# A two-layer hybrid backbone step: modulation products spread over three stages, and expert sums taken in three bfloat16 parts

## The diff under test

Modulation: between the chunks of `w_in` only part 1 of the layer is left, one quarter behind each of chunks 1 to 4. Part 2 of the layer comes behind the shifted rows, part 0 of the next layer ahead of the RWKV projections (`wdT`, `gdT`). Their quarters and the two halves of `w_out` go through two of the four ring buffers. Normed rows: the transposed rows of group 1 are now scaled and shifted on ScalarE, those of group 0 on VectorE as before. Small loads: the two loads of `c` are issued on SyncE's queue ahead of all else, and ScalarE performs a small SiLU before it waits for them. Experts: the slot weights are found by a one-column product (`weigh`) and multiplied in with the gate; the output of the down product is cut into three bfloat16 parts by ScalarE and VectorE, and added by bfloat16 products with the unweighted one-hot matrix. The core of the diff:

```diff
 def chunk_parts(l, c):
-    parts = [(l, j, q) for j in (1, 2) for q in range(4)] + [(l + 1, 0, q) for q in range(4)] * (l + 1 < LAYERS)
-    return parts[2 * c:2 * c + 2]
+    return [(l, 1, c - 1)] if 1 <= c <= 4 else []
+
+
+def ahead_parts(l):
+    return [(l + 1, 0, q) for q in range(4)] if l + 1 < LAYERS else []
...
-    t += [(("h1", g, n), "V") for g in range(2) for n in range(2)]
...
+    t += [((s, g, c), "V") for g in range(2) for c in range(5) for s in ("zp", "zn")]
+    t += [(("ada", l, 2), "A"), (("decay",), "V")]
+    t += [(("cqT", g), "A") for g in range(2)] + [(("ckvT", b), "A") for b in range(3)] + [(("modT", l, 2), "V")]
...
+    t += [(("ada", l + 1, 0), "A")] if ahead_parts(l) else []
...
+    p += ["uq", "ukv"]
+    spare = [("ada", l, 2, q) for q in range(4)] + [("ada",) + part for part in ahead_parts(l)]
+    spare += [("w_out", n) for n in range(2)]
+    return [(w, i % SLOTS) for i, w in enumerate(p)] + [(w, i % 2) for i, w in enumerate(spare)] + \
+        [("router", 2), ("shared", 3)]
+
...
+            c16 = v3(sm["c16"], 2)
+            for g, src in enumerate((a["c_ctx"].rearrange("(a n) -> a n", a=1), a["c"])):
+                sp.dma_start(c16[:, g, :], src.rearrange("a (p k) -> p (a k)", p=128)).then_inc(c_in, 16)
...
+                for q in range(4):
+                    ada_part(l, 2, q)
...
+                for la, j, q in ahead_parts(l):
+                    ada_part(la, j, q)
...
-                        for eng in "AV":
-                            pe.wait_ge(y_out_e[eng], free)
+                        pe.wait_ge(rest_ready, 2 * free)
...
-                        last = pe.transpose(P[:, tb, 256 + 128 * g:384 + 128 * g], ow[i][:, g, :], ident)
+                        last = mm(P[:, tb, 256 + 128 * g:384 + 128 * g], oh[i][:, g, :], identb, True, True)
                     last.then_inc(t_full, 1)
+
+                def weigh(i, n):
+
+                    for g in range(2):
+                        last = pe.matmul(P[:, gb, 0:1], ow[i][:, g, :], cst("ones")[:, 0:1], start=g == 0, stop=g == 1,
+                                         skip_group_check=True)
+                    last.then_inc(w_full, 1)
...
                 def combine(i, n):
 
-                    for eng in "AV":
-                        pe.wait_ge(y_out_e[eng], n + 1)
+                    pe.wait_ge(lo_ready, 2 * n + 2)
                     pe.nop().then_inc(narrow_turns, 1)
                     for g in range(2):
                         for h in range(2):
-                            last = pe.matmul(P[:, sums[2 * g + h], :], ohT[i][:, g, :],
-                                             yo[i][:, 512 * h:512 * h + 512], start=False, stop=True,
-                                             skip_group_check=True)
+                            for part in (y_hi, y_mid, y_lo):
+                                last = pe.matmul(P[:, sums[2 * g + h], :], ohT[i][:, g, :], part[:, h, :], start=False,
+                                                 stop=True, skip_group_check=True)
                     return last
 
...
+                    if not (final and u == 1):
+                        weigh(1 - u, n + 1)
...
+            act.wait_ge(zeroed, 1)
+            act.activation(sm["rs"][:, 0:1], sm["cT"][:, 4:5], ACT.Silu)
...
+                def columns(which):
+                    for h in range(2):
+                        name = (f"h{which + 1}", 1, h)
+                        b = f(l, name)
+                        for k in range(4):
+                            kk = 4 * h + k
+                            last = act.activation(hT[:, kk, 128:256], b[:, 128 * k:128 * k + 128], ACT.Identity,
+                                                  bias=modT[:, l, 3 * which, kk, 1:2],
+                                                  scale=modT[:, l, 3 * which + 1, kk, 1:2])
+                        done(last, name)
...
-                    act.activation(tT[i], P[:, tb, :], ACT.Copy).then_inc(t_ready, 1)
-
-                def y_half(i, n):
+                    act.activation(ohT[i], v3(P[:, tb, 256:512], 2), ACT.Copy)
+                    act.activation(aeT[i], v3(P[:, tb, 0:256], 2), ACT.Copy).then_inc(t_ready, 1)
+
+                def weights(i, n):
+                    act.wait_ge(w_full, n + 1)
+                    act.activation(slot_w[:, i:i + 1], P[:, gb, 0:1], ACT.Copy).then_inc(w_ready, 1)
+
+                def y_parts(n):
                     act.wait_ge(y_full, n + 1)
-                    act.activation(yo[i][:, 0:512], P[:, xy[0], :], ACT.Copy).then_inc(y_out_e["A"], 1)
+                    for h in range(2):
+                        act.activation(y_hi[:, h, :], P[:, xy[h], :], ACT.Copy).then_inc(hi_ready, 1)
+                    for h in range(2):
+                        act.wait_ge(rest_ready, 2 * n + (h + 1))
+                        act.activation(y_mid[:, h, :], y_rest[:, h, :], ACT.Copy).then_inc(mid_ready, 1)
 
...
-                    for g in range(2):
-                        for h in range(2):
-                            name = (f"h{which + 1}", g, h)
-                            b = f(l, name)
-                            for k in range(4):
-                                kk = 4 * h + k
-                                last = dve.tensor_scalar(hT[:, kk, 128 * g:128 * g + 128], b[:, 128 * k:128 * k + 128],
-                                                         modT[:, l, 3 * which + 1, kk, g:g + 1],
-                                                         modT[:, l, 3 * which, kk, g:g + 1], ALU.mult, ALU.add)
-                            done(last, name)
+                    for h in range(2):
+                        name = (f"h{which + 1}", 0, h)
+                        b = f(l, name)
+                        for k in range(4):
+                            kk = 4 * h + k
+                            last = dve.tensor_scalar(hT[:, kk, 0:128], b[:, 128 * k:128 * k + 128],
+                                                     modT[:, l, 3 * which + 1, kk, 0:1],
+                                                     modT[:, l, 3 * which, kk, 0:1], ALU.mult, ALU.add)
+                        done(last, name)
...
                     dve.wait_ge(silu_e, n + 1)
-                    tt(by_chunk(act_[i]), by_chunk_in(P[:, gb, FF:2 * FF]), by_chunk_in(sg[i]), ALU.mult
-                       ).then_inc(act_done, 1)
-
-                def y_half(i, n):
-                    dve.wait_ge(y_full, n + 1)
-                    dve.tensor_copy(yo[i][:, 512:1024], P[:, xy[1], :]).then_inc(y_out_e["V"], 1)
+                    dve.scalar_tensor_tensor(out=by_chunk(act_[i]), in0=by_chunk_in(P[:, gb, FF:2 * FF]),
+                                             scalar=slot_w[:, i:i + 1], in1=by_chunk_in(sg[i]), op0=ALU.mult,
+                                             op1=ALU.mult).then_inc(act_done, 1)
+
+                def y_parts(n):
+                    for h in range(2):
+                        dve.wait_ge(hi_ready, 2 * n + (h + 1))
+                        tt(y_rest[:, h, :], P[:, xy[h], :], y_hi[:, h, :], ALU.subtract).then_inc(rest_ready, 1)
+                    for h in range(2):
+                        dve.wait_ge(mid_ready, 2 * n + (h + 1))
+                        tt(y_lo[:, h, :], y_rest[:, h, :], y_mid[:, h, :], ALU.subtract).then_inc(lo_ready, 1)
```

More of the change, by code:

```diff
@@ L137, in plan @@
     t += [(("ada", 0, 0), "A"), (("modT", 0, 0), "V")] * (l == 0)
-    t += [(("h1", g, n), "V") for g in range(2) for n in range(2)]
+    t += [(("h1", g, n), "VA"[g]) for g in range(2) for n in range(2)]
     turning = None
@@ L174, in plan @@
     t += [(("out", n, g), "V") for n in range(2) for g in range(2)]
-    t += [(("h2", g, n), "V") for g in range(2) for n in range(2)]
+    t += [(("h2", g, n), "VA"[g]) for g in range(2) for n in range(2)]
     t += [(("route", g), "V") for g in range(2)]
@@ L217, in pieces @@
         p += [("w_in", c)] + [("ada",) + part for part in chunk_parts(l, c)]
-    return p + ["uq", "ukv"] + [("w_out", n) for n in range(2)] + ["router", "shared"]
+    p += ["uq", "ukv"]
[3 more added lines that the diff above has]
+        [("router", 2), ("shared", 3)]
+SLOTS = 4
 PIECES = [pieces(l) for l in range(LAYERS)]
-SLOTS = 4
-assert all(len(p) % SLOTS == 0 for p in PIECES) and EXPERTS % SLOTS == 0
+assert all(p[-12 if ahead_parts(l) else -8][1] == 0 for l, p in enumerate(PIECES))
 def last_tile(piece):
@@ L235, in parts_used, with index_of, held_by @@
     return 3 * (3 * la + j) + q + 1
+def index_of(l, what):
+    return [w for w, _ in PIECES[l]].index(what)
+def held_by(l, i):
+    earlier = [w for w, s in PIECES[l][:i] if s == PIECES[l][i][1]]
+    return earlier[-1] if earlier else None
 def ring_in_at(l, i):
-    return ring_before(l, i % SLOTS) + sum(16 * (1 + (w[0] == "w_in")) for w in PIECES[l][i % SLOTS:i + 1:SLOTS])
+    slot = PIECES[l][i][1]
+    return ring_before(l, slot) + sum(16 * (1 + (w[0] == "w_in")) for w, s in PIECES[l][:i + 1] if s == slot)
 def ring_before(l, s):
```

(108 more changed lines are left out.)

34 lines of the change are left out of this document (9 added, 25 removed).

## What the kernel has to compute

```python
mods = silu(c) @ ada_w + ada_b            # six vectors a layer: sh1, sc1, g1, sh2, sc2, g2
h = rmsnorm(x, norm1) * (1.0 + sc1) + sh1
z = h @ w_in                              # 1024 x 2896
mix = concat(mla(z), gdn(z), rwkv(z))     # gdn: short conv; rwkv: token shift
x = x + g1 * (mix @ w_out)
h = rmsnorm(x, norm2) * (1.0 + sc2) + sh2
# 64 experts, top 8 of sigmoid scores, and one shared expert
x = x + g2 * (sum_e weight_e * swiglu(h[tokens of e], w_gu[e], w_down[e]) + shared(h))
```

## Where the time went without the edit

| what | value |
|---|---|
| median of three runs | 2199.75 us |
| the profiled execution | 2201.21 us, span 2199.4 us |
| busy share of the span | PE 88%, PEld 49%, DVE 29%, ACT 20%, POOL 14% |
| stage 800 to 1000 us (expert pairs, layer 0) | PE busy 200.00 of 200.00 us, granted clock 1.00, DMA share 0.94, 369 GB/s |
| stage 60 to 200 us (`w_in` and shifts, layer 0) | PE busy 109.35 of 140.00 us, granted clock 0.93, DMA share 0.73 |
| stage 200 to 560 us (attention and recurrences, layer 0) | PE busy 296.48 of 360.00 us, granted clock 0.81, DMA share 0.13 |

### One profiled run, no edit

How to read it: one execution, slowest core, us unless ns; L and a number is a source line. 1 busy time by engine, 2 the same in 40 slices (tenths; PEclk the granted TensorE clock), 3 DMA queues, 4 the chain that set the end, 5 groups by cost and what they waited for, 6 DMA issues and landing times.

```text
span 2199.4 us, 34862 instructions
## 1 busy us (share of the span) xinstructions
PE 1935.8 (88%) x14122; PEld 1073.2 (49%) x14122; DVE 644.9 (29%) x1365; ACT 441.5 (20%) x800; POOL 301.2 (14%) x371
## 2 busy tenths in 40 slices
PE   3994978987999999999969867897789999999996
PEld 1343667854444444444434445877444444444442
DVE  1005566434211111111120338546232111111111
ACT  1013443312111111111110234514111111111111
POOL 0001040403840000000000101222068000000000
PEclk9997877798999999999989977869799999999998
DMA  8991000024899999999759400000449999999991
GB/s 324 348 355 42 13 2 3 3 104 172 322 374 360 371 370 369 369 357 374 301 184 366 166 8 8 5 1 3 179 182 384 362 371 371 368 366 363 371 372 70
DMA packets 97126, 518.56 MB, mean 236 GB/s; under 512 B 16256, under 2 KB 22016, under 8 KB 40064
## 3 DMA queue, kind: packets, MB, share of 16 engines
q1 hardware_dynamic: 80736, 505.57, 59.0%
q10 hardware_dynamic: 16288, 11.56, 1.8%
HBM read 515.20 MB, written 1.90 MB: 235 GB/s over the span
## 4 chain that ended last, share of the span: by engine, by line
PE 81%; DVE 10%; ACT 2%; DVEq 2%; issue 2%; ACTq 2%; DMA 1%; PEldq 0%; PEld 0%; SPq 0%
PE P L692 21%; PE P L1204 20%; PE P L1233 11%; PE P L1245 10%; PE P L1187 8%; PE P L892 5%; DVE PR L1700 2%; DVE W L1700 2%; PE P L718 2%; ACTq L1329 1%; PE P L689 1%; DVE hT L1736 1%; DMA ring<-in_w_in 1%; DVE z L1700 1%; DVE ring L1700 1%
## 5 line engine op out<-in xcount | busy, mean ns | idle before, releaser
L1204 PE MATMUL P<-ring,PR 128*64 128x512 f32 x2080 | 457.6, 592 | 3.1 <-DVE PR L2251 3.1
L1204 PEld LDWEIGHTS P<-ring,PR 128*64 128x64 f32 x2080 | 151.4, 137 | 296.5 <-issue 296.5
L692 PE MATMUL P<-ring,hT 128*128 128x512 f32 (+2 forms) x640 | 270.3, 586 | 26.5 <-DVE hT L1736 12.5
L1233 PE MATMUL P<-W,z 128*64 128x512 f32 x1040 | 237.5, 598 | 2.7 <-ACT z L1627 2.7
L1245 PE MATMUL P<-PR,z 128*128 128x512 f32 x520 | 234.1, 593 | 2.5 <-DVE PR L2260 2.5
L692 PEld LDWEIGHTS P<-ring,hT 128*128 128x128 f32 x640 | 126.0, 210 | 168.2 <-issue 141.9
L1700 DVE TENSOR_TENSOR PR<-P,PR 128x256 f32<-128x256 f32 (+1 forms) x111 | 63.6, 588 | 483.3 <-ACT PR L1623 432.1
L1187 PE MATMUL P<-z,PR 128*128 128x128 bf16 x2080 | 178.2, 219 | 0.9 <-DVE z L1700 0.9
L1187 PEld LDWEIGHTS P<-z,PR 128*128 128x128 bf16 x2080 | 135.5, 98 | 53.2 <-issue 53.2
L2260 DVE COPY PR<-P 128x512 f32<-128x512 f32 x65 | 44.9, 691 | 366.4 <-PE P L1233 366.4
L1233 PEld LDWEIGHTS P<-W,z 128*64 128x64 f32 x1040 | 69.5, 136 | 161.1 <-issue 161.1
(11 more groups left out here) (356 smaller groups left out, 2111.7 us busy)
## 6 DMA issues: line engine op xcount, KB each, us to landing
ring<-in_moe_w_gu SPq DMA_DIRECT2D x130, 2048.0 KB, 9.3
W<-in_moe_w_down SPq DMA_DIRECT2D x130, 1024.0 KB, 7.3
ring<-in_ada_w SPq DMA_DIRECT2D x24, 2048.0 KB, 11.8
ring<-in_w_in SPq DMA_DIRECT2D x20, 1024.0 KB, 13.9
ring<-in_w_out SPq DMA_DIRECT2D x4, 2048.0 KB, 9.2
ring<-in_shared_w_gu SPq DMA_DIRECT2D x2, 2048.0 KB, 8.4
ring<-in_w_in SPq DMA_DIRECT2D x4, 672.0 KB, 9.4
PR<-in_gdn_conv ACTq DMA_DIRECT2D x6, 384.0 KB, 12.6
```

Of the source, the lines that this page charges most:

```text
L692: return pe.matmul(out, lhsT, rhs, start=start, stop=stop)
L1204: last = pe.matmul(P[64 * s:64 * s + 64, gb, :], xe[i][:, k, 64 * s:64 * s + 64], v3(ring[s0 + s][:, :], KD)[:, k, :], start=k == 0, stop= ...
L1233: last = pe.matmul(P[64 * s:64 * s + 64, xy[h], :], aeT[i][:, f, 64 * s:64 * s + 64], down[s0 + s][:, f, 512 * h:512 * h + 512], start=f = ...
```

## Timing with the edit

Change in run time: -2.3%.

The changed kernel takes 2147.56 us (median of four runs, 2140.84 to 2152.48) against 2197.88 us before (four runs): a ratio of 0.9769, 95% interval 0.9739 to 0.9799, about 50 us less. The prediction was 2137 us with a range of 2108 to 2162. The profiled execution has a span of 2150.7 us, 48.7 us under that of before.

The account below looks back on a forecast made before the run. TensorE was taken to bound the kernel in the expert pairs, with no idle time there. The terms 35 - 3 + 14.5 + 5 + 7 - 5 + 9 gave 62.5 us less, so about 2137 us, range 2108 to 2162.

Parts of the forecast that it names:

- Pair steps: In the expert pairs: bfloat16 sums in place of float32 save 0.55 us a pair, 35 us over 63 pair steps.
- DMA keeps up: In the expert pairs: the DMA engines, busy 0.94 of that stage, should still keep up with a pair of 16.6 us.
- Chunks of layer 0: Front of layer 0: eight modulation quarters leave the w_in chunks, 14.5 us; the wait for w_in is worth about 5 us.
- Chunks of layer 1: Front of layer 1: four modulation quarters leave the w_in chunks, a gain of 7 us.
- Part 0 of layer 1: This modulation part has to reload two buffers and stands before products that VectorE waits for: 5 us back.
- Scaled rows: In the norms: scaling the rows takes 5.20 us on VectorE alone; halved, four times, it gives 9 us.
- Ends of the expert stages: Splitting of the results is exposed at three places where a sum follows its own down product: 3 us back.
- The start: Start of the kernel: held by ScalarE's blocked issue of the norm loads until 30 us, counted as unchanged.

## Looking back

### Why the prediction was right, and where its sizes were off

The time fell because TensorE, which is never idle in the expert pairs, has less to do there, and because modulation products left the places where TensorE was the limit. Of the 48.7 us between the two profiled spans the pairs are 32.1 us and the `w_in` chunks 29.9 us; 12.6 us were given back where the pairs end, and 4.5 us where weights were reloaded. The other 3.8 us are small, 2.8 of them from the first solve to the first gate product, a stretch that differed by more than that between executions of the same work. The forecast gain of 62.5 us was 12 us too high: the ends of the expert stages cost 9.6 us more than forecast, the scaled rows gave 5.9 us less and the pairs 2.9 us less, while the chunks of the two layers gave 3.4 us more.

- **Pair steps, forecast 0.55 us each and 35 us in all: right.** A pair fell from 17.12 to 16.58 us, 0.54 us. The sums went from 3.44 to 2.61 us and the turn from 0.22 to 0.11 us; the one-column products cost 0.40 us, and with them alone left out a pair took 16.16 us. First to last gate product of a layer holds 31 steps, of which the first has no sum in it, so two layers gave 32.1 us there; another 0.9 us a layer came in the last pair's own sum, in the stretch that is counted with the ends.
- **DMA keeps up: right.** Its busy share rose from 0.94 to 0.96 of the stage with TensorE busy all the time, and when the one-column products alone were left out and a pair took 16.16 us, with 0.98, TensorE still had no gap.
- **Chunks of layer 0, forecast 19.5 us: right, 20.8 us.** Eight quarters at 1.8 us are 14 to 14.5 us. TensorE's own idle time in front of the late `w_in` load had been only 3.7 us (the forecast took 5), though the chain of waits gave that load 20.55 us. The rest is in the main the clock: before, the first chunk and the one behind that wait took 16.36 and 15.70 us at mean granted clocks of 0.85 and 0.89, where a chunk at full clock takes 13.93; after, the first two took 29.40 us together.
- **Chunks of layer 1, forecast 7 us: 9.1 us**, of which the mixing behind them took 1.3 us back. Four quarters are 7.2 us; most of the rest is the first chunk, 16.7 us before and about 15.2 after. With the expert part undone and all else changed the chunks took the same 90.1 and 89.8 us.
- **Part 0 of layer 1, forecast 5 us back: right, 4.5 us in the profiled execution.** The chain shows a wait of 10.46 us for the reload, but VectorE was busy with its own work for 10.16 us of it and stood idle for 4.75 us behind it. With the reload alone taken away the stretch took 86.6 us instead of 90.4 (86.0 before the change), so it is the wait and not the products. In two other executions with the reload the stretch took 93.8 and 95.0 us, so the price can be nearer to 9 us; that the profiled one came so close to the forecast is in part luck.
- **Scaled rows, forecast 9 us for four halvings: the step that failed by its model.** Three gave 0.5 us each, and the first 1.7 us (5.24 us before, 3.55 after), 3.1 us in all. Half of the work did leave VectorE (5.19 to 2.64 us), but the rows of the second half exist only once TensorE has transposed them. In the second norm of layer 0 ScalarE began 1.8 us after VectorE and took 2.9 us, and the end moved from 5.24 to 4.77 us. In the first norm of layer 0, the one that gave 1.7 us, ScalarE began only 0.55 us after VectorE. The forecast halved one engine's busy time and did not look at its source.
- **Ends of the expert stages, forecast 3 us back: the term that was mis-sized, 12.6 us.** The forecast counted the split alone, in three places, at 1 us each. Two costs were missing.
  - First, behind the last sums TensorE's queue has to pass the branches for extra pairs before VectorE gets its signal. Before, that left one long gap of 2.5 us; after, a pause of 1.2 us, the greater part of it beside the last sums, and gaps of 2.1 and 2.2 us. Why the same branches cost more in the changed kernel is open. With the branches of layer 1 left out of both kernels, the stretch from the last down product to the first use of the sums fell from 15.38 to 8.05 us after the change and from 7.48 to 4.61 us before it: 4.5 of the 7.9 us between them are branches.
  - Second, a lower granted clock follows TensorE's wait of 3.5 us for the split: 1.00 before and through the wait, 0.91 over the next 2 us, 0.50 (1.2 GHz of 2.4) from 2124 to 2126 us, in the midst of the sums, which so took 4.3 us where they take 2.6 in a pair. In layer 0 the down product of the extra pair took 5.31 us instead of 3.67, at a mean granted clock of 0.77 (1078.5 to 1086 us).
  - The split itself was sized too low as well: 2.6 to 2.7 us in each of three places make 8 us. Against all this stand 1.8 us that the last regular pair's own sums saved in the two layers.
  - Together, 8.0 for the split, 4.5 for the branches, 1.6 for the slow down product and 0.8 for the slow sums, less 1.8 and less 0.5 for the scaled rows of layer 1 that fall into this stretch, make the 12.6 us. From the last gate product to the next layer, and to the end, the kernel before took 62.2 and 39.4 us, the changed one 67.8 and 46.4; with the expert part alone in the kernel before they were 67.0 and 46.9, and with it alone undone 61.8 and 41.2, so in the main the expert part makes them.
- **The start, forecast unchanged: right.** ScalarE still issues the norm loads until 30.4 us (29.9 before); that `c` is there earlier and the table of SiLU is asked for first changes nothing, since both wait behind that issue. The first modulation product began at 32.12 us, 0.5 us later than before.

The trace prices the two kinds of product: 0.86 us for 512 columns in float32 (3.44 us for four), 0.22 us in bfloat16 (2.61 us for twelve). The Trainium skill's page "FP8 and Floating Point Precision", section "TensorE Precision Notes", says that true float32 takes four passes through the array; the trace agrees, with a ratio of 3.95. Three bfloat16 parts against a one-hot matrix that bfloat16 holds without loss cost three such products instead of the price of four, which is the 0.83 us that was won.

Why the same float32 ending took 7.5 us in the kernel before and 9.3 us with only the rest of the change in it is open: the sums and the branches are the same there; that they stand elsewhere in the program is a guess at the reason and was not tried. That the expert part alone gave 25.6 us and all the rest alone 35.5 us, together 61 and not 50, lies in a stretch that neither touches, from the first solve to the first gate product: 20.0 of the 21.4 us of surplus in the profiled executions, with the same products at a mean granted clock of 0.82 in one run and 0.85 in another. Why the clock was granted otherwise is open.

### What to carry to other kernels

A one-hot matrix, or another operand that bfloat16 holds without loss, lets a float32 product be taken as three bfloat16 products, at three quarters of the price; in a stage where TensorE is never idle, what the products saved less what was added was the gain here, 0.83 and 0.11 less 0.40 us, to the hundredth of a microsecond. Price the splitting of the operand where the loop ends, and not only where it hides: at the last turn it is exposed, and so are the branches behind the loop and the lower clock that follows the wait. When work is shared between two engines, ask first when the second half of the input exists.

### What the runs showed of the hardware

- Passing three untaken branches is not free for TensorE's queue: leaving them out took 7.3 us from the stretch to the use of the sums in the changed kernel and 2.9 us in the one before. The chain shows one or two long gaps, 2.5 us in the kernel before, 2.1 and 2.2 us in the changed one, 1.2 us in the changed one with float32 sums, and short steps of the queue between them. In the stretch with two such gaps 0.07 MB went over the instruction queue in four packets; in the same stretch without the branches one packet of 0.02 MB. That the gaps are the loading of code fits this, but was not tried by itself.
- Executions of unchanged work differ by 7 us in the solves: 259.2 us at a mean granted clock of 0.82, 251.9 us at 0.85, with 2802 and 2806 products in the trace. Four runs of the changed kernel spread over 11.6 us; their mean granted clocks go from 0.925 (2152.48 us) to 0.932 (2140.84 us).
- A wait of TensorE of 3.5 us for the split was followed by a lower granted clock: 0.91 in the 2 us in which its work began again, 0.50 in the next 2; a wait of 0.8 us in the kernel before was not (1.00 from 2176 to 2182 us).
